# Gates and branches kept with tokens on the partitions in a hybrid trunk layer, with bias rows and regrouped filter work

**Profiler page.** One profiled execution on the slowest core, in us unless ns is written; L12 is line 12 of the kernel. 1 busy time (PEld: TensorE's weight loads), 2 busy tenths in 40 slices (PEclk: granted clock), 3 DMA queues, 4 the chain that ended last, 5 costly groups with the idle time before them and its releaser, 6 DMA issues.

```text
span 252.6 us, 3008 instructions; the slowest of 8 cores (250.2 to 252.6 us)
## 1 busy us (share of the span) xinstructions
PE 232.9 (92%) x1080; PEld 145.1 (57%) x1080; DVE 206.9 (82%) x219; ACT 180.5 (71%) x254; POOL 53.9 (21%) x44
## 2 busy tenths in 40 slices
PE   0599999999999999799999999799999999997793
PEld 0336687776666467466666664266666666685550
DVE  0314979795799999999859948999999999999934
ACT  2313884928979979988587758579999999998200
POOL 0001340002013000000000000220556567777210
PEclk9999999999999999999999999999999999999999
DMA  6999999999999999869999999999999999997201
GB/s 142 228 390 330 327 330 335 339 339 344 345 342 340 349 317 324 280 254 342 319 315 332 341 333 332 345 376 322 345 340 348 354 328 346 352 307 293 86 0 42
DMA packets 12296, 76.76 MB, mean 304 GB/s; under 512 B 1422, under 2 KB 1784, under 8 KB 3834
## 3 DMA queue, kind: packets, MB, share of 16 engines
q1 hardware_dynamic: 11760, 75.44, 88.7%
q10 hardware_dynamic: 522, 1.14, 1.8%
HBM read 76.04 MB, written 0.27 MB: 302 GB/s over the span
## 4 chain that ended last, share of the span: by engine, by line
PE 46%; DVE 44%; DMA 4%; issue 2%; ACT 1%; POOL 1%; SPq 0%; ACTq 0%
DVE stage_lo L989 32%; PE bank L469 12%; PE bank L471 11%; PE bank L470 11%; DMA stage<-w_q_dram 4%; PE bank L482 4%; DVE taps L1269 3%; PE bank L506 2%; PE bank L694 2%; DVE taps L1272 2%; DVE up_t L1275 2%; PE bank L702 1%; POOL stat L926 1%; DVE mem_lo L1017 1%; PE bank L703 1%
## 5 line engine op out<-in xcount | busy, mean ns | idle before, releaser
L989 DVE TENSOR_TENSOR stage_lo<-stage,w_hi 128x2048 fp32r<-128x2048 f32 (+1 forms) x65 | 146.0, 2275 | 8.2 <-ACT w_hi L724 8.0
L724 ACT ACTIVATE w_hi<-stage 128x2048 fp32r<-128x2048 f32 (+1 forms) x65 | 120.0, 1875 | 5.8 <-DMA stage<-w_mq_dram 4.0
L469 PE MATMUL bank<-w_hi,h_hi 128*66 128x512 f32 (+1 forms) x192 | 76.9, 400 | 1.4 <-DVE h_lo L1017 1.4
L470 PE MATMUL bank<-stage_lo,h_hi 128*66 128x512 f32 (+1 forms) x192 | 75.6, 394 | 0.0
L471 PE MATMUL bank<-w_hi,h_lo 128*66 128x512 f32 (+1 forms) x192 | 75.6, 394 | 0.0
L926 POOL TENSOR_TENSOR stat<-stat,neg_half 128x2 f32<-128x2 f32 (+3 forms) x7 | 11.2, 1599 | 143.8 <-DVE stat L1022 143.8
L469 PEld LDWEIGHTS bank<-w_hi,h_hi 128*66 128x66 f32 (+1 forms) x192 | 26.4, 138 | 18.0 <-DVE h_lo L1017 2.3
L471 PEld LDWEIGHTS bank<-w_hi,h_lo 128*66 128x66 f32 (+1 forms) x192 | 26.2, 137 | 18.3
L470 PEld LDWEIGHTS bank<-stage_lo,h_hi 128*66 128x66 f32 (+1 forms) x192 | 26.3, 137 | 15.3
L952 POOL TENSOR_TENSOR act<-up_t 128x128 f32<-128x128 f32 x11 | 18.8, 1709 | 33.2 <-ACT up_t L896 33.2
L742 ACT ACTIVATE tok<-bank,stat 66x512 f32<-66x512 f32 x14 | 9.6, 688 | 16.4 <-PE bank L482 8.7
(11 more groups left out here) (128 smaller groups left out, 220.6 us busy)
## 6 DMA issues: line engine op xcount, KB each, us to landing
stage<-w_up_dram SPq DMA_DIRECT2D x22, 1024.0 KB, 9.6
stage<-w_gate_dram SPq DMA_DIRECT2D x12, 1024.0 KB, 11.2
stage<-w_down_dram SPq DMA_DIRECT2D x8, 1024.0 KB, 10.3
stage<-w_conv_dram SPq DMA_DIRECT2D x6, 1024.0 KB, 26.8
stage<-w_branch_dram SPq DMA_DIRECT2D x6, 1024.0 KB, 6.9
stage<-w_o_dram SPq DMA_DIRECT2D x4, 1024.0 KB, 7.8
stage<-w_q_dram SPq DMA_DIRECT2D x4, 512.0 KB, 11.3
stage<-w_mk_dram SPq DMA_DIRECT2D x2, 1024.0 KB, 18.5
```

Source lines behind the costliest of these rows:

```text
L469: nc.tensor.matmul(dst, x_hi, hi, start=first, stop=False)
L470: nc.tensor.matmul(dst, x_hi, lo, start=False, stop=False)
L724: nc.scalar.activation(w_hi[:, s % SPLIT_SLOTS, 0:WIDTH[PIECES[n]]], staged(n), ACT.Copy).then_inc(hi_ready, 1)
L989: nc.vector.tensor_tensor(stage_lo[:, n % STAGE_SLOTS, part], staged(n), w_hi[:, s % SPLIT_SLOTS, part].bitcast(f32), ALU.subtract).then_i ...
```

**Starting point.**

| | us |
|---|---|
| time, median of 2 runs | 267.09 (266.88 to 267.3) |
| the profiled execution's own time | 254.99 |
| its span on the slowest core | 252.6 (cores 250.2 to 252.6) |
| PE busy | 232.9 (92%) |
| DVE busy | 206.9 (82%) |
| ACT busy | 180.5 (71%) |
| POOL busy | 53.9 (21%) |
| DMA | 76.76 MB, mean 304 GB/s |
| chain that ended last | PE 46%, DVE 44%, DMA 4% |

**Task.**

```python
h = rms_norm(x, norm_mix)
b_c, c_c, x_c, q, k, v, mq, g = split(h @ w_in)          # D = 1024, three gates of 1024 features
y_conv = (b_c * causal_dwconv(c_c * x_c, conv_w)) @ w_br_conv
y_attn = sliding_window_attention(q, k, v, ...) @ w_br_attn
y_mem = memory_attention(mq, mk, mv) @ w_br_mem
g_conv, g_attn, g_mem = split(sigmoid(g + b_gate), 3)
merged = g_conv * y_conv + g_attn * y_attn + g_mem * y_mem
x = x + merged @ w_o
h = rms_norm(x, norm_ffn)
gt, val = split(causal_dwconv(h @ w_up, ffn_conv_w, ffn_conv_b), 2)   # 3 taps, 2 x 2816 features
x = x + (silu(gt) * val) @ w_down
```

**Patch.** Gates and branch results stay with tokens on the partitions. The bias of the gates comes as rows, broadcast to 66 partitions by the host (66x3072 floats), and DVE scales a gate's sum and adds the bias in one operation; ACT then takes one sigmoid of 66x512. DVE multiplies the branch's bank straight with its gate and adds it to `merged` (66x1024). Only `merged` is transposed, in two halves, and then split from PSUM: ACT takes the high part, DVE the low part. In the filter stage DVE multiplies both older taps in one operation over overlapping windows (so the parameters are laid out by chunk), and its product, the sum of the two and the addition to the newest tap are put at different places between the splits. Some splits get other leads.

```diff
@@ -58,7 +58,7 @@
...
 
-PARAM_WIDTHS = (("gain_mix", KD), ("gain_mem", KD), ("gain_ffn", KD), ("gate_bias", 3 * KD), ("conv_taps", TAPS * CB),
+PARAM_WIDTHS = (("gain_mix", KD), ("gain_mem", KD), ("gain_ffn", KD), ("conv_taps", TAPS * CB),
                 ("q_gain", 1), ("k_gain", 1), ("mq_gain", 1), ("mk_gain", 1), ("ffn_bias", 2 * FB),
...
@@ -146,18 +146,15 @@
...
     for j in range(1, GATE_CHUNKS):
-        raw("gate", j, parts=(0,))
-        result("gate", j - 1)
-        raw("gate", j, parts=(1,))
+        raw("gate", j)
         if j == 1:
             result("mattn")
-    before = ("gate", GATE_CHUNKS - 1)
     for key in BRANCHES:
         raw("branch", *key, parts=(0,), of=1)
-        result(*before)
-        before = ("branch", *key)
+        if key == (1, 1):
+            result("merged", 0)
     raw("wo", 0, parts=(0,))
-    result(*before)
+    result("merged", 1)
     raw("wo", 1, parts=(0,))
...
@@ -200,7 +197,7 @@
...
 
-def trunk(nc, x_in, mem_in, tables_in, rows_in, rel_in, w_q, w_kv, w_mk, w_mq, w_mv, w_conv, w_gate,
+def trunk(nc, x_in, mem_in, tables_in, rows_in, rel_in, gate_bias_in, w_q, w_kv, w_mk, w_mq, w_mv, w_conv, w_gate,
           w_branch, w_o, w_up, w_down, out):
...
@@ -271,12 +268,15 @@
...
         squares_out, x2_own, y = cut(D, parts=T, back=0), cut(D, parts=OWN), cut(D, parts=OWN)
+        merged, merge_tmp = cut(D, parts=T, back=0), cut(COLS, parts=T)
         with nc.sbuf_tensor("mem_hi", [P, KD, MEM], f32r) as mem_hi, nc.sbuf_tensor("mem_lo", [P, KD, MEM], f32r) as mem_lo:
             pass
-        sig, merged, merge_tmp = sb("sig", [P, 3 * KD, T]), sb("merged", [P, KD, T]), sb("merge_tmp", [P, QB, T])
+        with nc.sbuf_tensor("older_taps", [P, 2, QB, T], f32) as older_taps:
+            pass
         a_hi = [h_hi[:, n * QB:(n + 1) * QB, TC:TC + T] for n in range(2)] + [sb("a_mem_hi", [P, QB, T], f32r)[:, :, :]]
         a_lo = [h_lo[:, n * QB:(n + 1) * QB, TC:TC + T] for n in range(2)] + [sb("a_mem_lo", [P, QB, T], f32r)[:, :, :]]
-        sb("rest_of_mem_hi_lo", [P, 2 * KD * MEM - (4 * KD + 3 * QB) * T])
+        gate_bias = sb("gate_bias", [T, 3 * D])
+        sb("rest_of_mem_hi_lo", [P, 2 * KD * MEM - 2 * QB * T - 3 * D])
 
...
@@ -286,6 +286,7 @@
...
         bias, probs = cut(NH, TK, parts=T, back=attention_width - QB * TC - 2 * QB * T - 2 * NH * TK), cut(NH, TK, parts=T)
+        gates = cut(3 * D, parts=T, back=attention_width - QB * TC - 2 * QB * T - 2 * NH * TK)
         FLIP = (NH - 1) * REL + TK
...
@@ -305,11 +306,16 @@
...
 
-        def tap_weights(i, tap):
-
-            a = PARAM_AT["ffn_taps"] + tap * 2 * FB
-            return params[:, a:a + 2 * FB].rearrange("p (h b) -> p h b", h=2)[:, :, 2 * i:2 * i + 2].unsqueeze(3)\
-                .broadcast_to([P, 2, 2, OWN])
+        def older_windows(i):
+
+            row, _, column = blocks(("up", i), T).ap
+            return bass.AP(tensor=blocks(("up", i), T).tensor, offset=blocks(("up", i), T).offset,
+                           ap=[row, [1, HALO], [T, 4], [1, OWN]])
+
+        def older_weights(i):
+            a = PARAM_AT["ffn_taps"]
+            return params[:, a:a + HALO * 2 * FB].rearrange("p (t b) -> p t b", t=HALO)[:, :, 4 * i:4 * i + 4].unsqueeze(3)\
+                .broadcast_to([P, HALO, 4, OWN])
 
...
@@ -630,9 +638,7 @@
...
             for j in range(1, GATE_CHUNKS):
-                project(("gate", j), own_hi, own_lo, parts=(0,))
-                turn(("gate", j - 1))
-                project(("gate", j), own_hi, own_lo, parts=(1,))
+                project(("gate", j), own_hi, own_lo)
                 if j == 1:
...
@@ -645,15 +651,18 @@
...
 
-            before = ("gate", GATE_CHUNKS - 1)
+            def turn_merged(half):
+                pe.wait_ge(merged_ready, half + 1)
+                transposes(("merged", half), [merged[:, (half * QB + c) * P:(half * QB + c + 1) * P] for c in range(QB)])
+
             for branch, half in BRANCHES:
                 if branch == 0:
                     pe.wait_ge(conv_split, 1)
                 else:
                     wait_taken(pe, ("attn",) if branch == 1 else ("mattn",))
                 project(("branch", branch, half), a_hi[branch], a_lo[branch], parts=(0,), of=1)
-                turn(before)
-                before = ("branch", branch, half)
+                if (branch, half) == (1, 1):
+                    turn_merged(0)
 
...
@@ -661,11 +670,11 @@
...
 
-            pe.wait_ge(merged_split, 1)
+            wait_taken(pe, ("merged", 0))
             project(("wo", 0), m_hi, m_lo, parts=(0,))
-            turn(before)
+            turn_merged(1)
             project(("wo", 1), m_hi, m_lo, parts=(0,))
-            pe.wait_ge(merged_split, 2)
+            wait_taken(pe, ("merged", 1))
             project(("wo", 0), m_hi, m_lo, parts=(1,))
...
@@ -807,6 +816,8 @@
...
                 take(("mv", t), mv_t[:, t, :], bank[BANK[("mv", t)]][:, :], one_stat("mem", t))
+
+            act_.dma_start(gate_bias[:, :], gate_bias_in).then_inc(gate_bias_loaded, 16)
             split_to("conv", 0, "piece", 1)
...
@@ -845,11 +856,9 @@
...
             def gate(j):
-                act_.wait_ge(pe_done, DONE[("gate", j)])
-                for c in range(QB):
-                    ins = nc.scalar.activation(sig[:, QB * j + c, :], blocks(("gate", j), T)[:, c, :], ACT.Sigmoid,
-                                               bias=param("gate_bias", QB * j + c))
-                ins.then_inc(taken[BANK[("gate", j)]], 1)
+                wait_taken(act_, ("raw", ("gate", j)))
+                at_j = slice(j * COLS, (j + 1) * COLS)
+                nc.scalar.activation(gates[:, at_j], gates[:, at_j], ACT.Sigmoid).then_inc(gates_ready, 1)
 
...
@@ -863,11 +872,11 @@
...
                 split_past("branch", *key, "piece", 0)
-                take_raw(("branch", *key))
                 if key == BRANCHES[0]:
                     gate(GATE_CHUNKS - 1)
-
-
+            take_hi(("merged", 0), m_hi[:, 0:QB, :])
+            split_past("wo", 0, "piece", 0, lead=3)
+            take_hi(("merged", 1), m_hi[:, QB:2 * QB, :])
             split_past("wo", 1, "piece", 1)
...
@@ -885,7 +894,7 @@
...
                 for c in range(4):
-                    feature = c // 2 * FB + 2 * i + c % 2
+                    feature = 4 * i + c
                     ins = nc.scalar.activation(up_t[:, i % 3, c, :], blocks(("up", i), T)[:, c, HALO:T], ACT.Identity,
...
@@ -908,7 +917,7 @@
...
                     last_tap(UP_CHUNKS - 1)
-                if j == 1:
+                if j == 2:
                     silu(UP_CHUNKS - 2)
...
@@ -1190,12 +1199,13 @@
...
                 name = ("raw", ("gate", j))
-                r = RAWS.index(name)
-                dve.wait_ge(pe_done, DONE[RAWS[r - TOK_SLOTS][1]])
                 dve.wait_ge(pe_done, DONE[name])
-                nc.vector.tensor_scalar(tok[0:T, r % TOK_SLOTS, :], bank[BANK[name]][0:T, :], one_stat("x", 0, T), None,
-                                        ALU.mult).then_inc(taken[BANK[name]], 1)
-
+                at_j = slice(j * COLS, (j + 1) * COLS)
+                nc.vector.scalar_tensor_tensor(out=gates[:, at_j], in0=bank[BANK[name]][0:T, :], scalar=one_stat("x", 0, T),
+                                               in1=gate_bias[:, at_j], op0=ALU.mult, op1=ALU.add)\
+                    .then_inc(taken[BANK[name]], 1)
+
+            dve.wait_ge(gate_bias_loaded, 16)
             take_gate(0)
...
@@ -1203,7 +1213,7 @@
...
                         .then_inc(taken[BANK[("mprobT", 1)]], 1)
-                split_past("gate", j, "piece", 1, lead=4)
+                split_past("gate", j, "piece", 1, lead=min(j + 1, 3))
                 take_gate(j)
...
@@ -1211,27 +1221,32 @@
...
             def merge(branch, half):
-                name = ("branch", branch, half)
-                at_half = slice(half * QB, (half + 1) * QB)
-                gate = sig[:, branch * KD + half * QB:branch * KD + (half + 1) * QB, :]
-                wait_taken(dve, ("gate", 2 * branch + half))
+                name = ("raw", ("branch", branch, half))
+                at_half = slice(half * COLS, (half + 1) * COLS)
+                j = 2 * branch + half
+                dve.wait_ge(gates_ready, j + 1)
                 dve.wait_ge(pe_done, DONE[name])
-                tmp = merge_tmp[:, :, :] if branch else merged[:, at_half, :]
-                nc.vector.tensor_tensor(tmp, blocks(name, T), gate, ALU.mult).then_inc(taken[BANK[name]], 1)
+                tmp = merge_tmp if branch else merged[:, at_half]
+                nc.vector.tensor_tensor(tmp, bank[BANK[name]][0:T, :], gates[:, j * COLS:(j + 1) * COLS], ALU.mult)\
+                    .then_inc(taken[BANK[name]], 1)
                 wait_taken(dve, name)
                 if branch:
-                    then(nc.vector.tensor_tensor(merged[:, at_half, :], merged[:, at_half, :], tmp, ALU.add))
-                if branch == 2:
```

(68 more changed lines are left out.)

**Forecast.** From 103 us to the filter stage's end, three engines and the DMA were taken to run nearly level. With 1 us from the filter and 1 to 1.5 us from the tail, 2.5 us off gave 264.6 us, range 261.0 to 268.3.

**Outcome.** Slower: a run takes 3.0% more time than it did.

The changed kernel takes 1.0298 times the time of the kernel before, with a 95% interval of 1.0257 to 1.034: it is slower by 3%, where a ratio of about 0.99 was forecast. In microseconds the median of all its runs is 268.14, against 267.02 of the kernel before in the same series; the medians lie closer together than the ratio says because many runs of both met a lowered TensorE clock on some cores, and the ratio leaves those out. The profiled execution took 263.09 us, its span on the slowest core 261.3 us, against 254.99 and 252.6 before.

What follows compares the result with a forecast made beforehand.

Steps and rivals of the forecast that it cites:

- The step that failed: Filter stage: DVE's older taps take 1.5 us instead of 1.7, without waits; ACT unchanged; 0.1 us gained per chunk.
- The strongest way to the other side: Timed runs: DMA alone sets the pace, bias rows cost 2.4 us, merges stall PE 1 us; 270 us; slower by over 2%: 0.04.
- Gates and branches: Between 103 and 154 us: PE saves 2.5 us of transposes; waiting 1 to 2 us for a merge takes most back.
- DMA as the next limit: Filter stage: ACT, unchanged there, and the DMA leave a gain of 0.1 us per chunk, 1 us in all.
- Tail: After the last weights: DVE, which trailed them by some 3 us, catches up 1 to 1.5 us.

**Why the prediction was wrong.**

The forecast was 264.6 us, 0.9% faster, with a range of 261.0 to 268.3 us; measured was a ratio of 1.0298 (1.0257 to 1.034).

**The main cause: a ring of waits between ACT and DVE in the filter stage.** ACT's silu of chunk i-2 needs DVE's addition to the same chunk. The change moved that addition (the older filter taps added to the newest), on DVE, from the turn before to a place behind both splits of turn i, and the first of them needs ACT's copy of turn i, which stands behind ACT's previous silu. So each turn holds silu 0.21, copy 1.94, split 2.29, sum 0.33, split 2.20 and addition 0.34 us one after another, 7.34 us with the gaps. No engine has that much work in a turn: DVE is idle for 1.58 us of it and ACT for 1.69 us, PE was busy for 21.07 of the 25 us from 190 to 215 us, and the two pieces of weights take the DMA 6.1 us. From the first to the last product of the older taps the stage took 72.25 us instead of 62.19; the gates part had gained 1.4 us by then, and the span grew by 8.7 us, from 252.6 to 261.3 us. Four runs show that it is the ring. With silu one chunk later and DVE untouched, the cores at full clock spanned 247.5 to 251.7 us (258.4 to 261.3 in the changed kernel) and silu's wait fell from 19.0 to 2.9 us. With the new operations kept but sum and addition put back behind their product, the kernel took 0.9902 times the time of before (0.9861 to 0.9943). The new filter stage alone, in the kernel before, took 1.0377 times (1.0346 to 1.0408). With silu put ahead of ACT's eviction and last taps of the same turn, these joined the ring, and the period rose to 9.09 us, where adding up the durations had given 9.08.

**The step that failed.** The prediction summed the filter stage engine by engine: DVE 1.5 us of taps instead of 1.7 "and no waits", ACT "unchanged in the filter", the DMA 6.1 us a chunk, so 0.1 us gained per chunk. These loads were about right (0.69, 0.42 and 0.42 us of taps measured); what was left out is that a period has a second bound, the longest ring of waits through two engines. The change took the short waits out of DVE's own order of work, but ACT then got DVE's result one turn later. The trace of before has every duration that the ring needs, a copy of 1.9 us, splits of 2.3 us, additions of 0.4 us and a silu of 0.3 us; the order in the two loops of the diff, laid side by side, has the ring. The prediction does not add up the ring.

**The strongest way to the other side.** For a slower ending the prediction named the bias rows, 2.4 us of a full DMA, and stalls of PE for another 1 us, 270 us in all (its own terms add up to 270.5). It was the wrong one: the slower ending came, by another mechanism. The rows did arrive (77.55 MB instead of 76.76), and the DMA was full in the gates stretch, 343 GB/s instead of 299; yet the first residual addition came at 149.37 instead of 151.15 us. A kernel without the bias rows was not run.

**Gates and branches: direction right.** The prediction gave PE 2.5 us less of transposes and took 1 to 2 us back for its wait for the last merges. From 130 to 148 us PE was busy for 16.57 instead of 18.00 us; it waited 0.5 us for the merged half that it was to transpose and 0.9 us for DVE's low part of it, as forecast. But the forecast sum, 1 us for the filter and 1 to 1.5 us for the tail out of 2.5, leaves at most 0.5 us for this part, and a gain of 1.4 to 1.8 us was there when the filter stage began. With the ring taken out by the old places of sum and addition, the first product of the older taps started at 169.7 us on the median core instead of 170.8, so 1.1 us earlier.

**DMA as the next limit: right.** The prediction gave 0.1 us per chunk, 1 us in all, before the DMA binds. In the kernel with sum and addition put back behind their product, DVE's turn is 6.07 us, ACT waits 9.9 us for the weights of this stage instead of 1.0, and from the first to the last product the median core took 61.3 us (60.6 to 62.3) instead of 62.2. That the cheaper filter operations gave this 0.9 us is not shown: with the gates part of the change and the filter stage of before, three cores took 61.3 to 62.6 us. The Trainium skill, "HBM Reference", section "Specifications (TRN2)", gives about 358 GB/s as what is effective per core when two cores share a memory domain. The trace comes near it: stretches of 13 us and more with a DMA share of 1.00 moved 319 to 348 GB/s on the slowest cores of the two kernels, with all cores at work.

**Tail: wrong.** It was to give 1 to 1.5 us, as DVE would catch up with the last weights. From the last product of the older taps to the end, the kernel with sum and addition put back took 18.2 to 18.9 us, against 18.2 to 18.3 us before, and the changed kernel 18.3 to 18.4 us. Nothing was gained there. That the ratio of that kernel with sum and addition put back, 0.990, is close to the 0.991 forecast for the change is luck: a gain in the gates part that the sum had not counted stands in for the tail.

**The order of a queue.** The Trainium skill says in "PSUM — Partial Sum Buffer", section "Engine vs sequencer instructions", that the queues of ScalarE, VectorE and GpSimd are strictly first in, first out. The trace agrees: ACT's next copy, for which the profile shows no wait of its own, started 0.21 us after the start of the silu that stood ahead of it had waited 1.69 us.

**What to carry to other kernels.**

Before an operation is moved to spare its engine a wait, write down, for one turn of the loop, what it feeds on the other engine and what that one feeds back, and add up the durations round the ring; compare the sum with the load of the busiest engine. When the producer is moved behind the splits of the next turn, the consumer may have to lag by one turn more; here that one line on ACT, or moving the addition one split earlier on DVE, was enough to open the ring. In a profile the sign is two engines with regular waits for each other, of the same size each turn, while the busy time of both falls.

**What the hardware showed that was not expected.**

**POOL beside DVE.** POOL's spans changed with what DVE did beside them. Between 176 and 234 us its product of two tiles, the same instruction in both kernels, took 1776 ns in the kernel before and 462 ns in the changed one; first before, then after:

```profile
L952 POOL TENSOR_TENSOR act<-up_t 128x128 f32<-128x128 f32 x10 | 17.8, 1776 | 28.4 <-ACT up_t L896 28.4
L958 POOL CAST act_pair<-act 128x128 fp32r<-128x128 f32 x9 | 14.3, 1587 | 0.6
```

```profile
L961 POOL TENSOR_TENSOR act<-up_t 128x128 f32<-128x128 f32 x8 | 3.7, 462 | 58.4 <-ACT up_t L905 58.4
...
L967 POOL CAST act_pair<-act 128x128 fp32r<-128x128 f32 x8 | 2.3, 290 | 0.5
```

Before, these fell beside DVE's splits, which have two inputs in SBUF: a cast that began at 201.08 us ended at 203.31 us, just behind a pair of splits that ended at 203.16 us. In the changed kernel they fall beside DVE's product, which has one input in PSUM, and into the 1.58 us in which DVE waits. DVE's idle time is not needed for it: in the kernel with sum and addition in their old places DVE waited for only 1.4 us before its splits in this stretch, and the casts, which fell beside its product, were as short:

```profile
L961 POOL TENSOR_TENSOR act<-up_t 128x128 f32<-128x128 f32 x10 | 7.9, 790 | 55.6 <-ACT up_t L905 55.6
...
L967 POOL CAST act_pair<-act 128x128 fp32r<-128x128 f32 x9 | 2.6, 292 | 0.6
```

DVE's splits in the same stretch took 2376 ns in the kernel before and 2289 ns in the other two, so the two engines seem to have held each other up. The Trainium skill says in "SBUF — State Buffer", section "SBUF: two separate sides", that VectorE and GpSimd share a pair of ports, and that a DVE operation with two SBUF inputs and a GpSimd operation that reads SBUF shut each other out for a whole instruction. The three traces agree with it; no run here isolated it.

**A short wait of PE and its clock.** On the slowest core of the kernel with sum and addition in their old places, an ACT copy that began at 221.18 us had waited 1.30 us for its weights, and PE, waiting for ACT's eviction behind it, had nothing to do for 1.85 us up to 223.72 us. Its granted clock was 1.00 up to 224 us, 0.72 in the next microsecond, 0.50 (the level of 1.2 GHz instead of 2.4) from 225 to 227 us, and 1.00 again from 228 us. The turns there took 6.97 and 6.73 us instead of 6.07.

**The ring and the clock.** The ring's period did not follow TensorE's clock: in the run with silu put first it was 9.09 us with granted clocks of 0.84 to 0.86 in that stretch, the figure worked out from durations at full clock. PE has no place in this ring.
